# A hybrid attention and convolution layer on eight cores: keys transposed by their own projection and scaled by a spread row, front reordered, and the search's middle in a PSUM column

## The chip, the cores and the metric

The kernel runs on the 8 cores of one Trainium2 chip. Each core computes 128 of the 1024 tokens of the output (one block of queries), and every core computes keys and values for all 1024 tokens by itself; the cores exchange nothing. The time is the device time of the slowest core, in microseconds, for one execution.

## What is computed

One layer. The input is normed and modulated, projected, and sent through two branches: sparse attention, in which an indexer picks the 256 best keys of each query, and a convolution branch. Cut to what matters:

```python
mod = silu(c) @ w_ada + b_ada                      # shift, scale, gate
h = rmsnorm(x, g_pre) * (1 + scale) + shift
q, k, v, g_att, q_i, k_i, w_i, u_glu, g_conv = split(h @ w_in)
# sparse attention, per query t
iscore[t, s] = sum_h w_i[t, h] * relu(q_i[t, h] . k_i[s])      # 4 heads of 64, s <= t
sel = top_k(iscore, 256)
o = softmax(q . k[sel] / 8 - slope * distance) @ v[sel]        # 8 heads of 64, one shared k, v
# convolution branch
u = a * sigmoid(g);  y = causal_depthwise_conv(u, 31 taps) + b_dw
y = silu(layernorm(y)) @ w_pw2 + b_pw2
out = x + gate * rmsnorm(concat(o * silu(g_att), y * silu(g_conv)) @ w_out, g_post)
```

## The kernel before, in words

Everything is written out by hand, one instruction list for each engine, with semaphores between them; the order of the lines is the order on the engine. PE is the matrix engine, DVE the vector engine, ACT the scalar engine, POOL is GpSimd, SP issues the DMAs. All is float32 but for some operands of the indexer and the scores.

**Front.** The transposed input comes in 8 blocks of 128 features by 1024 tokens (`xt`). For block j, ACT scales the 192 columns of the weights of indexer key, key and value by `g1` (`scale_kv`, tile `kvp`), and PE multiplies with the block as the stationary operand, 8 matmuls of 192 columns (`project_x`), which gives tokens by features in PSUM. `g1` comes from the modulation's weights: `strip_rows(n)` multiplies a quarter of them by the conditioning vector, ACT keeps the row (`keep_row`), `strip_columns(n)` turns it into columns, and DVE makes two columns of `g1` (`scale_column`). ACT squares each block (`square_x`), DVE adds the squares (`add_square`), and PE sums them over features (`L584`). From these sums come the tokens' `rstd`. The core's own 158 tokens (`xown`, 30 of them a halo) have an `rstd` of their own: `sqo` and `sqs` are their squares, one matmul sums them (`L476`), and `rx_bc` is the root and its reciprocal, refined by `inverse_root`. Then ACT scales the projected tokens by `rstd` (tile `kvs`), PE turns the two keys (`transpose_keys`, `L547`, once here for the indexer and once later for attention), and ACT and DVE split the indexer's keys into `ki_hi` and `ki_lo`. Four quarters follow, each with `strip_rows`, `bias_rows`, `indexer_queries` (`L518`, which needs the own input `h` of two blocks, one made by DVE and one by ACT), `strip_columns`. POOL meanwhile prepares `ndm`, the distances with the causal mask.

**Search.** After the indexer's logits (`L627`) the four heads are added into `xs` on DVE, and DVE looks for each query's 256th largest score, bit by bit: 15 rounds on the upper half of the number, 16 on the lower. A round counts the keys whose digit is at least `cand` (`count`, `L1251`, 1024 columns), makes a step from the count (`L1265`) and adds it to `cand` (`L1267`); each waits for the one before. Between counts DVE does small parts of the other branch by tables of round numbers: `glu` at `U_ROUND`, `q_low` at `Q_ROUND`, `conv_sum` at `CONV_ROUND`, `conv_gate` at `GC_ROUND`.

**Beside the search.** PE multiplies the GLU input, the queries, the convolution's taps, the gate of the convolution; ACT and POOL compute the rest of the taps. `conv_sum` adds the two parts. From it PE's list goes on with `conv_mean` (`L664`), the gate's partial products, `conv_variance`, the 16 score products with the attention gate and `pointwise` among them, and `conv_half` (`L741`), the output product of the convolution half. ACT copies the scores to SBUF in the same order, and after the ninth copy it computes the sign of every score against the threshold.

**End.** DVE finishes the mask, adds it to each head's scores with the row maximum (`row_max`, `L1313`), ACT takes the exponent (`exps`), PE turns the probabilities (`turn`, `L755`) and multiplies by the values (`L776`) and by `w_out`.

## Time and profile before

| | us |
|---|---|
| median of 2 runs | 188.62 (188.46 to 188.78) |
| the profiled execution | 188.68 |
| its span, slowest core (core 1) | 186.9 |
| spans of the 8 cores | 182.2 to 186.9 |
| busy on core 1: PE, DVE, ACT, POOL | 162.4, 127.0, 94.2, 69.3 |

The profile is of one execution and shows one core at a time, core 1 unless another is named. The time lies 1.8 us above the span of the slowest core, which is what the program takes before its first and after its last instruction. A row of the chain of waits or of the timeline begins with its start in us from the span's start and its length in us. Ends of matmuls are modelled. PE's clock appears as the granted clock, 1.00 for 2.4 GHz and 0.50 for 1.2 GHz.

### The profile page before, as it was taken

The page shows a single profiled execution, that of the slowest core. Times are in us where ns is not written, and L with a number is a line of the kernel's source. Part 1 is how long each engine was busy: PE and PEld are TensorE (multiplying, and loading weights), DVE is VectorE, ACT ScalarE, POOL GpSimd, SP SyncE. Part 2 cuts the span into 40 slices and gives each one's busy share as a digit, 9 for nine tenths or more (in the row PEclk, how much of TensorE's full clock was granted, in tenths as well). Part 3 has the DMA queues.
Part 4 walks back from the last instruction along what each step waited for, and adds up shares of the span by engine and source line. Part 5 has one row for each costly group of instructions (what it writes and reads, how often), then busy time and mean ns, then how long its engine had stood idle before and what let it go on. Part 6 is the DMA issues. An engine that isn't in the chain of part 4 may idle for free.

```text
span 186.9 us, 3241 instructions; the slowest of 8 cores (182.2 to 186.9 us)
## 1 busy us (share of the span) xinstructions
PE 162.4 (87%) x1196; PEld 130.2 (70%) x1196; DVE 127.0 (68%) x271; ACT 94.2 (50%) x208; POOL 69.3 (37%) x111
## 2 busy tenths in 40 slices
PE   0159999998999799999999996799999988999850
PEld 0139789897767699999999996426579435877610
DVE  1400328586723268999999999899999989966232
ACT  3040446572533366588889622017776855774120
POOL 1999500000400104079988990201877700000020
PEclk9999999999589999999999999569999999999995
DMA  6999999999999999995999238000000194000003
GB/s 119 266 323 314 338 340 324 355 349 335 345 333 345 354 352 330 344 308 167 339 241 321 94 123 330 2 0 2 0 0 4 49 323 189 0 4 0 0 0 114
DMA packets 6351, 37.72 MB, mean 202 GB/s; under 512 B 704, under 2 KB 832, under 8 KB 3904
## 3 DMA queue, kind: packets, MB, share of 16 engines
q1 hardware_dynamic: 6336, 37.52, 60.5%
q8 instruction: 9, 0.15, 0.3%
q14 instruction: 6, 0.05, 0.1%
HBM read 36.99 MB, written 0.52 MB: 201 GB/s over the span
## 4 chain that ended last, share of the span: by engine, by line
DVE 44%; PE 38%; DMA 6%; ACT 4%; issue 4%; SPq 1%; DVEq 0%; POOLq 0%; POOL 0%; ACTq 0%
DVE tie L1251 22%; PE psum L460 12%; DMA xt<-x_t 6%; PE psum L437 4%; PE psum L786 4%; DVE small L1267 4%; DVE small L1265 4%; PE psum L776 3%; PE psum L755 3%; PE psum L518 2%; ACT sc L1033 2%; DVE sc L1313 2%; PE psum L547 2%; DVE tie L1291 2%; PE psum L452 1%
## 5 line engine op out<-in xcount | busy, mean ns | idle before, releaser
L460 PE MATMUL psum<-kvp,xt 128*128 128x192 f32 x128 | 25.4, 357 | 1.5 <-DMA xt<-x_t 1.4
L460 PEld LDWEIGHTS psum<-kvp,xt 128*128 128x128 f32 x128 | 23.0, 208 | 3.1 <-ACT kvp L835 1.9
L1407 POOL TENSOR_TENSOR yp<-yp,prod 128x256 f32<-128x256 f32 x32 | 24.2, 755 | 2.5
L923 ACT ACTIVATE prod<-u,colt 128x128 f32<-128x128 f32 x64 | 20.8, 392 | 1.6 <-POOL yp L1407 0.2
L1251 DVE TENSOR_SCALAR_CACHE_REDUCE tie<-lower,small 128x1024 f16<-128x1024 uint16 x16 | 20.4, 1278 | 0.5
L1251 DVE TENSOR_SCALAR_CACHE_REDUCE tie<-upper,small 128x1024 f16<-128x1024 int16 x15 | 19.2, 1277 | 0.4
L575 PEld LDWEIGHTS psum<-h,ag_w 128*128 128x128 f32 x128 | 17.5, 189 | 0.3
L575 PE MATMUL psum<-h,ag_w 128*128 128x158 f32 x128 | 17.7, 297 | 0.0
L1117 DVE TENSOR_TENSOR sqacc<-sqacc,sq 128x1024 f32<-128x1024 f32 x7 | 8.6, 1223 | 10.4 <-ACT sq L842 10.2
L1033 ACT ACTIVATE sc<-sc,small 128x1024 f32<-128x1024 f32 x8 | 9.2, 1149 | 8.9 <-DVE small L1315 8.8
L826 ACT COPY srow<-psum 128x256 f32<-128x256 f32 x8 | 3.0, 372 | 19.2 <-PE psum L437 19.2
L1379 POOL TENSOR_TENSOR diag_w<-colt 128x128 f32<-128x128 f32 x32 | 11.4, 395 | 3.2 <-DVE colt L1076 3.2
L437 PE MATMUL psum<-scale_w,c_pad 128*32 128x256 f32 x64 | 5.1, 447 | 8.5 <-DMA scale_w<-w_scale 8.5
L1453 POOL TENSOR_TENSOR small<-small 128x1 f32<-128x1 f32 x1 | 0.2, 193 | 32.5 <-ACT oq_junk L1058 32.5
L1384 POOL TENSOR_TENSOR ndm<-nd,xs 128x1024 f32<-128x1024 f16 x1 | 2.1, 2135 | 26.9 <-DVE xs L1148 26.9
L755 PEld LDWEIGHTS psum<-colt,sc 128*128 128x128 f32 x64 | 7.0, 140 | 5.2 <-ACT sc L1033 4.0
L755 PE MATMUL psum<-colt,sc 128*128 128x128 f32 x64 | 8.4, 276 | 1.9 <-ACT sc L1033 1.9
L1012 ACT ACTIVATE sc<-psum 128x512 f32<-128x512 f32 x16 | 8.8, 613 | 2.5 <-PE psum L720 2.5
L1313 DVE CUSTOM_DVE_ANT_0 sc<-sc,xsb 128x1024 f32<-128x1024 f32 x8 | 9.7, 1217 | 0.0
L437 PEld LDWEIGHTS psum<-scale_w,c_pad 128*32 128x32 f32 x64 | 1.9, 121 | 10.1 <-issue 9.6
L1092 DVE SCALAR_TENSOR_TENSOR small<-psum,small,colt 128x1 f32<-128x1 f32 x8 | 1.4, 212 | 10.8 <-PE psum L452 10.8
L776 PE MATMUL psum<-pt,v 128*64 128x128 f32 x128 | 7.9, 276 | 0.7 <-ACT pt L1040 0.7
(210 smaller groups left out, 363.1 us busy)
## 6 DMA issues: line engine op xcount, KB each, us to landing
scale_w<-w_scale SPq DMA_DIRECT2D x4, 1024.0 KB, 15.5
xt<-x_t SPq DMA_DIRECT2D x8, 512.0 KB, 19.5
shift_w<-w_shift SPq DMA_DIRECT2D x4, 1024.0 KB, 25.7
ag_w<-w_ag SPq DMA_DIRECT2D x4, 1024.0 KB, 23.1
gate_w<-w_gate SPq DMA_DIRECT2D x8, 512.0 KB, 9.3
wo<-w_out SPq DMA_DIRECT2D x2, 2048.0 KB, 9.0
q_w<-w_q SPq DMA_DIRECT2D x1, 2048.0 KB, 27.9
gc_w<-w_gc SPq DMA_DIRECT2D x1, 2048.0 KB, 19.0
```

The source lines that it names most:

```text
L437: ins = nc.tensor.matmul(psum[strip:strip + 32, STRIP_BANK[n], 0:QUARTER], c_pad[:, k, :], w[:, quarter, k, :], start=(k < 4), stop=(k >= 4))
L460: last = nc.tensor.matmul(psum[:, b // 2, (b % 2) * KV:(b % 2 + 1) * KV], xt[:, j, b * P:(b + 1) * P], kvp[:, j % 2, :], start=(j == 0 and ...
L575: ins = nc.tensor.matmul(psum[:, AG_BANK[b], 0:EXT], ag_w[:, b, k, :], h[:, k, :], start=(k == 0), stop=(k == KC - 1))
L755: last = nc.tensor.transpose(psum[:, 2 * (i % 2) + a, b * P:(b + 1) * P], sc[:, i, (4 * a + b) * P:(4 * a + b + 1) * P], ident)
L776: last = nc.tensor.matmul(psum[e * HD:(e + 1) * HD, O_BANK[p], 0:P], v[:, b, :], pt[:, (2 * p + e) % 4, b * P:(b + 1) * P], start=(b == 0) ...
L923: ins = nc.scalar.activation(prod[:, step % PRODS, c, :], u[:, 2 * pair + c, k:k + P], ACT.Copy, scale=col("w_dw", TAPS * (2 * pair + c) + k))
L1012: nc.scalar.activation(sc[:, n // 2, halves(n % 2)], psum[:, SCORE_BANK[n % 4], :], ACT.Copy, scale=2.0 ** (n // 2 + 1) * HD ** -0.5).then ...
L1033: nc.scalar.activation(sc[:, i, :], sc[:, i, :], ACT.Exp, bias=nb[:, i % 2:i % 2 + 1], scale=2.0 ** -(i + 1), accum_out=denom[:, i:i + 1]) ...
L1251: link(V.tensor_scalar(tie[:], digit, at_least, None, ALU.is_ge, ALU.add, accum_out=cnt))
L1313: link(V.tensor_tensor_reduce(out=sc[:, i, :], in0=sc[:, i, :], in1=xsb[:], scale=1.0, scalar=3.0 * NEG, op0=ALU.add, op1=ALU.max, accum_o ...
L1379: G.tensor_tensor(diagonal_of(n), ident, col("w_dw", TAPS * c + k).broadcast_to([P, P]), ALU.mult)\
L1407: add = G.tensor_tensor(yp[:, cs, :], yp[:, cs, :], part, ALU.add)
```

## The change

Keys. `project_x` now has the scaled weights as the stationary operand: two matmuls of 512 columns give the two keys, features by tokens, and two of 64 rows give the values, transposed. So the keys need no turning. Their `rstd` now has to lie along the free dimension: DVE multiplies the identity by `rstd` (tile `rstd_diagonals`, 128x512 twice), PE multiplies that by ones (`rstd_row`), ACT copies the two rows (`rstd_rows`), and DVE multiplies the keys by them (`scale_keys`). `ki_hi` is made by 4 copies of 64 partitions, `ki_lo` half by DVE and half by POOL, the attention keys' sum with their bias by POOL. The values are turned later (`turn_values`) and scaled and biased by POOL.

Front order. `kvp` has four buffers for two; the scalings of a pair stand together and ahead of the squares around them; the square sums stand ahead of the last block's value matmuls; DVE makes `g1` ahead of the addition beside it; the refinement of the own reciprocal goes to POOL; ACT's table for the square root is loaded at the start.

Search. `middle` is a column in PSUM bank 0 (the first score bank is now 6), scaled to the digit. The count takes it as a second tensor, broadcast; `doubled` is made ahead of the count and waits for nothing that the count does not; and one instruction makes the next middle from the count. The tables of round numbers are changed.

Three semaphores of loads and one of the gate rows are merged. The diff, cut to its core:

```diff
-U_ROUND = {1: 0, 3: 1, 5: 2, 8: 3}
+U_ROUND = {1: 0, 4: 1, 7: 2, 10: 3}
 Q_ROUND = {15: 0, 16: 1}
-CONV_ROUND = 20
+CONV_ROUND = 23
 GC_ROUND = 29
...
+                for a in range(2):
+                    nc.tensor.matmul(psum[:, BANK_KEYS + a, :], kvp[:, j % 4, 0:P], xt[:, j, halves(a)], start=(j == 0),
+                                     stop=(j == KC - 1))
+                if columns is not None:
+                    strip_columns(columns)
+                if j == KC - 1:
+                    square_sums()
+                for a in range(2):
+                    last = nc.tensor.matmul(psum[a * HD:(a + 1) * HD, BANK_VALUES, :], kvp[:, j % 4, P:KV],
+                                            xt[:, j, halves(a)], start=(j == 0), stop=(j == KC - 1))
+                last.then_inc(s_xp, 1)
+
+            def square_sums():
+
+                pe.wait_ge(s_sqa, KC - 1)
+                pe.wait_ge(s_g1, KC)
                 for b in range(TB):
-                    last = nc.tensor.matmul(psum[:, b // 2, (b % 2) * KV:(b % 2 + 1) * KV], xt[:, j, b * P:(b + 1) * P],
-                                            kvp[:, j % 2, :], start=(j == 0 and b % 2 == 0), stop=(j == KC - 1),
-                                            skip_group_check=True)
-                    if b == 3 and columns is not None:
-                        strip_columns(columns)
-                last.then_inc(s_xp, 1)
+                    last = nc.tensor.matmul(psum[:, BANK_COL, SSQ + b:SSQ + b + 1], sqacc[:, b * P:(b + 1) * P],
+                                            ones[:, 0:1], start=True, stop=True)
+                last.then_inc(s_sums, 1)
+
+            def rstd_row(a):
...
+                pe.wait_ge(s_spread, a + 1)
+                if a == 1:
+                    pe.wait_ge(s_vt, 2)
+                nc.tensor.matmul(psum[:, BANK_ROWS, :], ones[:], spread[:, 4 * a:4 * a + 4, :].rearrange("p b t -> p (b t)"),
+                                 start=True, stop=True).then_inc(s_rows, 1)
...
-            pe.wait_ge(s_sqa, KC - 1)
-            pe.wait_ge(s_g1, KC)
-            for b in range(TB):
-                last = nc.tensor.matmul(psum[:, BANK_COL, SSQ + b:SSQ + b + 1], sqacc[:, b * P:(b + 1) * P],
-                                        ones[:, 0:1], start=True, stop=True)
-            last.then_inc(s_sums, 1)
             strip_rows(4)
             strip_columns(4)
+            pe.wait_ge(s_vv, 1)
+            rstd_row(0)
             strip_rows(5)
-            pe.wait_ge(s_vv, 1)
-            transpose_keys(0, BANK_KVT, s_kvt)
+            rstd_row(1)
             bias_rows(0)
             indexer_queries(0)
...
+            nc.scalar.activation(vc, ident[:, 0:1], ACT.Sqrt)
...
             keep_row(1)
             square_x(1)
             scale_kv(2)
+            scale_kv(3)
             square_x(2)
-            scale_kv(3)
             keep_row(2)
             square_x(3)
+            scale_kv(4)
+            scale_kv(5)
             act.wait_ge(s_xo, 16)
             nc.scalar.activation(sqo[:], xown[:], ACT.Square).then_inc(s_sqo, 1)
-            scale_kv(4)
             square_x(4)
-            scale_kv(5)
             keep_row(3)
-            square_x(5)
             scale_kv(6)
-            square_x(6)
             scale_kv(7)
-            square_x(7)
             act.wait_ge(s_vv, 1)
             nc.scalar.activation(rx_bc[:], mu_own, ACT.Sqrt).then_inc(s_sqrt, 1)
+            square_x(5)
+            square_x(6)
+            square_x(7)
...
+            act.wait_ge(s_xp, KC)
+            nc.scalar.copy(values_t[:], psum[:, BANK_VALUES, :]).then_inc(s_vt, 1)
             keep_row(4)
-            act.wait_ge(s_xp, KC)
-            act.wait_ge(s_rstd, 1)
-            for b in range(TB):
-                nc.scalar.activation(kvs[:, b, :], psum[:, b // 2, (b % 2) * KV:(b % 2 + 1) * KV], ACT.Copy,
-                                     scale=rstd[:, b:b + 1]).then_inc(s_kvs, 1)
+
+            def keep_rstd_row(a):
+
+                act.wait_ge(s_rows, a + 1)
+                nc.scalar.copy(rstd_bc[:, halves(a)], psum[:, BANK_ROWS, :]).then_inc(s_vt, 1)
+
+            def ki_high(a):
+
+                act.wait_ge(s_kts, a + 1)
+                for p in range(2):
+                    nc.scalar.copy(ki_hi[p * HD:(p + 1) * HD, halves(a)], keys_t[0:HD, halves(a)]).then_inc(s_kih, 1)
+
+            keep_rstd_row(0)
             keep_row(5)
+            keep_rstd_row(1)
             own_input(1)
-            act.wait_ge(s_kvt, 1)
-            act.wait_ge(s_sums, 2)
-            nc.scalar.copy(ki_hi[:, halves(0)], psum[:, BANK_KVT, :]).then_inc(s_kih, 1)
+            ki_high(0)
             own_input(3)
             keep_row(6)
-            nc.scalar.copy(ki_hi[:, halves(1)], psum[:, BANK_KVT + 1, :]).then_inc(s_kih, 1)
+            ki_high(1)
             own_input(5)
             keep_row(7)
...
 
             scale_column(0)
             scale_column(1)
-            add_square(1)
             scale_column(2)
             scale_column(3)
+            add_square(1)
             add_square(2)
             scale_column(4)
             scale_column(5)
@@ -1128,20 +1166,35 @@
             dve.wait_ge(s_sqo, 1)
             V.tensor_reduce(sqs[:], sqo[:].rearrange("p k t -> p t k"), mybir.AxisListType.X, ALU.add).then_inc(s_sqs, 1)
             add_square(4)
+            own_variance()
             scale_column(6)
             scale_column(7)
-            own_variance()
+            dve.wait_ge(s_sqrt, 1)
+            V.reciprocal(rx_bc[:], rx_bc[:]).then_inc(s_rec, 1)
             add_square(5)
             add_square(6)
             add_square(7)
-            dve.wait_ge(s_sqrt, 1)
-            inverse_root(rx_bc[:], mu_own, own_tmp)
+            dve.wait_ge(s_root_own, 1)
+            V.tensor_tensor(xown[:], xown[:], rx_bc[:].rearrange("p (a t) -> p a t", a=1).broadcast_to([P, KC, EXT]),
+                            ALU.mult).then_inc(s_xn, 1)
             dve.wait_ge(s_sums, 2)
             V.tensor_scalar(ms, psum[:, BANK_COL, SSQ:SSQ + TB], 1.0 / D, EPS, ALU.mult, ALU.add).then_inc(s_ms, 1)
             dve.wait_ge(s_root, 1)
             inverse_root(rstd, ms, pw8, s_rstd)
-            V.tensor_tensor(xown[:], xown[:], rx_bc[:].rearrange("p (a t) -> p a t", a=1).broadcast_to([P, KC, EXT]),
-                            ALU.mult).then_inc(s_xn, 1)
+            dve.wait_ge(s_rstd, 1)
+            for a in range(2):
+                V.tensor_tensor(spread[:, 4 * a:4 * a + 4, :],
+                                ident.rearrange("p (b t) -> p b t", b=1).broadcast_to([P, 4, P]),
+                                rstd[:, 4 * a:4 * a + 4].rearrange("p (b t) -> p b t", t=1).broadcast_to([P, 4, P]),
+                                ALU.mult).then_inc(s_spread, 1)
+
+            def scale_keys(a):
+
+                dve.wait_ge(s_xp, KC)
+                dve.wait_ge(s_vt, a + 2)
+                V.tensor_tensor(keys_t[:, halves(a)], psum[:, BANK_KEYS + a, :], rstd_bc[:, halves(a)], ALU.mult)\
+                    .then_inc(s_kts, 1)
+
...
             own_input(0)
+            scale_keys(0)
+            scale_keys(1)
             own_input(1)
-            ki_low(0)
             own_input(2)
-            ki_low(1)
+            ki_low()
             own_input(3)
...
-                link(V.tensor_scalar(tie[:], digit, at_least, None, ALU.is_ge, ALU.add, accum_out=cnt))
-
-            count(xs[:], 0.0)
+
+            between_counts()
+            link(V.tensor_scalar(tie[:], xs[:], 0.0, None, ALU.is_ge, ALU.add, accum_out=cnt))
             link(V.tensor_scalar(sign, cnt, float(TOPK), 2.0, ALU.is_ge, ALU.mult))
             link(V.tensor_scalar(sign, sign, -1.0, None, ALU.add))
             V.tensor_scalar(upper[:], xs[:].bitcast(BF16)[:, 1::2], sign, 0.0, ALU.mult, ALU.add)
-            V.memset(cand, float(1 << 14))
+            V.memset(middle, 0.5)
...
                 rounds[0] += 1
-                count(digit, cand)
-                link(V.tensor_scalar(step_up, cnt, wanted, float(1 << bit), ALU.is_ge, ALU.mult))
-                back = (1 << bit) / 2 if bit else 1
-                link(V.tensor_scalar(out, cand, step_up, float(-back), ALU.add, ALU.add))
+                between_counts()
+                V.tensor_scalar(doubled, middle, 2.0, -0.5 if bit else -1.0, ALU.mult, ALU.add)
+                link(V.scalar_tensor_tensor(out=tie[:], in0=digit, scalar=0.5 ** (bit + 1),
+                                            in1=middle.broadcast_to([P, T]), op0=ALU.mult, op1=ALU.is_ge, accum_out=cnt))
+                link(V.tensor_scalar(out, cnt, wanted, doubled, ALU.is_ge, ALU.add))
 
             for bit in range(14, -1, -1):
-                search_bit(upper_int, bit, cand)
...
+            pool.wait_ge(s_rec, 1)
+            link(G.tensor_tensor(own_tmp, rx_bc[:], rx_bc[:], ALU.mult))
+            link(G.tensor_tensor(own_tmp, own_tmp, mu_own, ALU.mult))
+            link(G.tensor_scalar(own_tmp, own_tmp, -0.5, 1.5, ALU.mult, ALU.add))
+            G.tensor_tensor(rx_bc[:], rx_bc[:], own_tmp, ALU.mult).then_inc(s_root_own, 1)
             pool.wait_ge(s_nd, 16)
             pool.wait_ge(s_pen, 1)
             G.tensor_tensor(ndm[:], nd[:], xs[:], ALU.add).then_inc(s_ndm, 1)
+            pool.wait_ge(s_kts, 2)
+            pool.wait_ge(s_kih, 4)
+            G.tensor_tensor(ki_lo[0:HD, :], keys_t[0:HD, :], ki_hi[0:HD, :], ALU.subtract).then_inc(s_kilp, 1)
             for p in range(2):
                 pool.wait_ge(s_h[p], HC)
             G.tensor_scalar(h[:, :, 0:HALO], h[:, :, 0:HALO], col("halo"), None, ALU.mult).then_inc(s_halo, 1)
 
+            pool.wait_ge(s_halo, 1)
+            pool.wait_ge(s_kbc, 1)
+            G.tensor_tensor(kk[HD:P, :], keys_t[HD:P, :], kb[HD:P, :].broadcast_to([HD, T]), ALU.add).then_inc(s_kkp, 1)
...
-            pool.wait_ge(s_kbc, 1)
-            G.tensor_tensor(v[:], kvs[:, :, P:KV], vb[:].rearrange("p (a d) -> p a d", a=1).broadcast_to([P, TB, HD]), ALU.add)\
+            pool.wait_ge(s_vraw, 1)
+            link(G.tensor_tensor(v[:], v[:], rstd.rearrange("p (b d) -> p b d", d=1).broadcast_to([P, TB, HD]), ALU.mult))
+            G.tensor_tensor(v[:], v[:], vb[:].rearrange("p (a d) -> p a d", a=1).broadcast_to([P, TB, HD]), ALU.add)\
```

How the order changes on three engines. First ACT in the front, from the square of block 3 to the last square (`kvp` are the scaled weights, `sq` a block's squares, `sqo` the own squares, `rx_bc` the own root, `srow` a kept row). Before:

```order
L842 ACTIVATE sq<-xt 128x1024
L856 ACTIVATE sqo<-xown 128x1264
L835 ACTIVATE kvp<-kv_w,small 128x192
L842 ACTIVATE sq<-xt 128x1024
L835 ACTIVATE kvp<-kv_w,small 128x192
L826 COPY srow<-psum 128x256
L842 ACTIVATE sq<-xt 128x1024
L835 ACTIVATE kvp<-kv_w,small 128x192
L842 ACTIVATE sq<-xt 128x1024
L835 ACTIVATE kvp<-kv_w,small 128x192
L842 ACTIVATE sq<-xt 128x1024
L867 ACT_TABLE_LOAD
```

And now:

```order
L867 ACTIVATE sq<-xt 128x1024
L860 ACTIVATE kvp<-kv_w,small 128x192 x2
L883 ACTIVATE sqo<-xown 128x1264
L867 ACTIVATE sq<-xt 128x1024
L851 COPY srow<-psum 128x256
L860 ACTIVATE kvp<-kv_w,small 128x192 x2
L889 ACTIVATE rx_bc<-own_variance 128x158
L867 ACTIVATE sq<-xt 128x1024 x3
```

The own squares now stand behind two scalings, and the squares of blocks 5, 6 and 7 behind both scalings of the last pair and the own root.

Second PE at the end of the projection, with what each waits for. Before, `L460` is the projection and `L584` the square sums:

```order
L460 MATMUL psum<-kvp,xt 128x192 [waits landed_x7,kv_weights_scaled]
L460 MATMUL psum<-kvp,xt 128x192 x7
L584 MATMUL psum<-ones,sqacc 128x1 [waits g1_ready,squares_added]
L584 MATMUL psum<-ones,sqacc 128x1 x7
L437 MATMUL psum<-shift_w,c_pad 32x256 [waits landed_shift0,shift_row_ready]
```

And now, `L470` the keys, `L486` the square sums, `L477` the values, `L447` the rows of a shift quarter and `L495` the `rstd` rows:

```order
L470 MATMUL psum<-xt,kvp 128x512 [waits landed_x7,kv_weights_scaled]
L470 MATMUL psum<-xt,kvp 128x512
L486 MATMUL psum<-ones,sqacc 128x1 [waits g1_ready,squares_added]
L486 MATMUL psum<-ones,sqacc 128x1 x7
L477 MATMUL psum<-xt,kvp 64x512 x2
L447 MATMUL psum<-shift_w,c_pad 32x256 [waits landed_shift0,shift_row_ready]
L447 MATMUL psum<-shift_w,c_pad 32x256 x7
L462 MATMUL psum<-ones,srow 128x1 [waits mean_squares_ready,shift_row_ready]
L462 MATMUL psum<-ones,srow 128x1
L495 MATMUL psum<-rstd_diagonals,ones 128x512 [waits rstd_diagonals_ready,own_variance_ready]
```

The sums moved ahead of the values, so the values now wait with them for the last addition of squares; the turning of the keys has gone, and each `rstd` row stands around a group of shift rows.

Third POOL between the early diagonals and the own input's halo (`rx_bc`, `own_tmp` are the refinement, `ki_lo` the low part of the indexer's keys). Before:

```order
L1379 TENSOR_TENSOR diag_k<-colt 128x128 x16
L1384 TENSOR_TENSOR ndm<-nd,xs 128x1024
L1387 TENSOR_SCALAR h<-h,colt 128x8x30
L1391 COPY yp<-colt 128x512
L1393 MEMSET xsb 128x1024
```

And now:

```order
L1434 TENSOR_TENSOR diag_k<-colt 128x128 x16
L1438 TENSOR_TENSOR own_tmp<-rx_bc 128x158
L1439 TENSOR_TENSOR own_tmp<-own_tmp,own_variance 128x158
L1440 TENSOR_SCALAR own_tmp<-own_tmp 128x158
L1441 TENSOR_TENSOR rx_bc<-rx_bc,own_tmp 128x158
L1444 TENSOR_TENSOR ndm<-nd,xs 128x1024
L1447 TENSOR_TENSOR ki_lo<-keys_scaled,ki_hi 64x1024
L1450 TENSOR_SCALAR h<-h,colt 128x8x30
L1454 TENSOR_TENSOR kk<-keys_scaled,small 64x1024
```

POOL has six operations more before the search, one of them, `ki_lo`, among the quarters.

## Rows read from the trace of the kernel before

**Rows 1.** Spans and mean granted clock of two of the cores

```profile
core 1: 186.9 us, clock 0.951
core 3: 182.2 us, clock 0.985
```

**Rows 2.** The search and after it, from the chain that ended last: start, us, what

```profile
77.84 1.30 DVE tie L1251 x2
79.16 0.22 DVE small L1265
79.41 0.23 DVE small L1267
...
79.97 1.21 DVE tie L1251 x2
...
117.33 0.69 DVE yc L1224
```

**Rows 3.** Timeline from the convolution's sum on: start, us, what, idle before it

```profile
118.07 2.08 PE L664 MATMUL psum<-yc,ones 128*128 128x128 f32 x8 [2.78 <-DVE yc L1224]
...
146.79 5.39 PE L741 MATMUL psum<-wo,yt 128*128 128x512 f32 x12
...
153.05 1.09 PE L755 MATMUL psum<-colt,sc 128*128 128x128 f32 x8 [0.87 <-ACT sc L1033]
```

**Rows 4.** Projection at full clock, from the chain

```profile
36.07 6.61 PE psum L460 x40
```

**Rows 5.** Matmuls into half the array's columns, from the timeline

```profile
158.73 1.97 PE L776 MATMUL psum<-pt,v 128*64 128x128 f32 x32
```

**Rows 6.** Timeline of the front

```profile
28.18 1.25 ACT L856 ACTIVATE sqo<-xown 128x1264 f32<-128x1264 f32 x1
...
28.77 0.34 DVE L1092 SCALAR_TENSOR_TENSOR small<-psum,small,colt 128x1 f32<-128x1 f32 x2 [3.59 <-PE psum L452]
...
30.16 2.48 DVE L1129 TENSOR_REDUCE sqs<-sqo 128x158 f32<-128x1264 f32 x1
...
32.70 0.54 PE L476 MATMUL psum<-sqs,ones 128*128 128x158 f32 x2
...
36.36 0.46 ACT L835 ACTIVATE kvp<-kv_w,small 128x192 f32<-128x192 f32 x1 [0.73 <-DVE small L1092]
...
38.01 1.04 ACT L842 ACTIVATE sq<-xt 128x1024 f32<-128x1024 f32 x1
...
40.74 1.14 DVE L1102 RECIPROCAL rx_bc<-rx_bc 128x158 f32<-128x158 f32 x1 [0.26 <-ACT rx_bc L867]
...
42.51 1.84 PE L584 MATMUL psum<-ones,sqacc 128*128 128x1 f32 x16
...
44.46 0.17 DVE L1140 TENSOR_SCALAR small<-psum 128x8 f32<-128x8 f32 x1 [1.23 <-PE psum L584]
```

**Rows 7.** Timeline of the first quarter

```profile
48.10 2.27 DVE L1160 TENSOR_SCALAR h<-xown,small,shift_pad 128x158 f32<-128x158 f32 x1
48.14 2.13 POOL L1384 TENSOR_TENSOR ndm<-nd,xs 128x1024 f32<-128x1024 f16 x1 [26.94 <-DVE xs L1148]
...
52.87 1.16 PE L518 MATMUL psum<-h,qi_w 128*128 128x128 f32 x8
```

**Rows 8.** PE in two stretches of the front: length, busy (x records), granted clock, DMA share, GB/s

```profile
46.00:48.00 2.00, 2.00 (x16) 0.50 0.98 324
...
50.00:52.00 2.00, 2.00 (x22) 0.50 1.04 352
```

**Rows 9.** DVE groups by form: busy, mean ns of one | idle before

```profile
L1217 DVE TENSOR_TENSOR q<-psum,q 64x512 fp32r<-64x512 f32 x2 | 1.4, 690 | 0.1
L1303 DVE SCALAR_TENSOR_TENSOR gat<-gat 128x512 f32<-128x512 f32 x1 | 0.7, 682 | 0.0
```

**Rows 10.** Two unlinked copies from PSUM, from the timeline

```profile
63.15 0.16 DVE L1177 COPY small<-psum 128x1 f32<-128x1 f32 x1 [2.68 <-PE psum L508]
63.23 0.15 DVE L1178 COPY small<-psum 128x1 f32<-128x1 f32 x1
```

116 lines of the change are left out of this document (65 added, 51 removed).

## The prediction, made before the run

> **What bounds the kernel now.** I read the spans of the cores first [rows 1]: the slowest core, which sets the time, has the lower mean clock on PE, and a core with a higher clock is 4.7 us shorter. Then the chain of waits, in order of time. It has three parts: PE in the front, DVE through the whole search, and PE, ACT and DVE in the end. Taken alone it says that the search is the bound. A round starts every 1.82 us (77.84 to 79.16 for the count, 0.25 for each small operation) [rows 2], 31 times, 56 us. The third view tells otherwise: the timeline of PE beside the search. PE stands idle for 2.78 us and starts again at 118.07, when DVE has done `conv_sum` at 117.33 [rows 2, 3]. From there it is busy to the end of the first three parts of `conv_half` at 152.18 (146.79 and 5.39), and the first turn of probabilities starts at 153.05, after only 0.87 us of waiting [rows 3]. So two chains run side by side from 117.33 on, DVE's and PE's, and PE's is 0.87 us shorter. What DVE saves behind `conv_sum` is worth 0.87 us and no more; what it saves ahead of `conv_sum` counts in full, as far as the 2.78 us of idle PE and what PE itself saves allow.
>
> My sum is made against the profiled execution, 188.68 us (span 186.9 and 1.8 around it); the median of the runs is 188.62.
>
> **Search.** A count ahead of which stands something else takes 1.21 us (at 79.97), one that follows a small operation directly 1.30 [rows 2]; the second has to fetch a scalar that has just been written. The new count takes the middle as a second tensor and a constant scalar, so I price it at 1.21, plus the 0.03 until the next starts: 1.24. That its second tensor lies in PSUM costs nothing that I can see: 512 columns took 690 ns with one tensor from PSUM and 682 with both from SBUF [rows 9]. The dependent small operation stays at 0.25 [rows 2]. `doubled` is linked to nothing; two such copies from PSUM stood 0.08 us apart [rows 10]. Round: 1.24 + 0.25 + 0.08 = 1.57, against 1.82. Lower end 1.49: the small step without the second scalar's cost, 0.21, and `doubled` all but hidden, 0.04. Upper end 1.75: `doubled` shows its whole 0.15 [rows 10], and 0.11 more, the size of the scalar fetch (1.30 less 1.21, and a little), for two scalars at once and a column written to PSUM and read at once, which no row shows. I take 1.57, since all but the PSUM write has a row.
>
> The Trainium skill, "VectorE: DVE Perf Modes", section on the TRN2 errata, gives a Vector instruction with a PSUM source 120 fixed cycles and one with SBUF 58. At 0.96 GHz that is an estimate of 65 ns more for each, 130 ns a round; the two rows above differ by 8 ns, so the trace doesn't bear it out. By the page the round would be 1.70.
>
> Ahead of `conv_sum` there were 19 rounds, 34.6 us; with `CONV_ROUND` at 23 there are 22, and 22 x 1.57 = 34.5. So `conv_sum` comes where it came, 0.1 earlier. The 9 rounds behind it instead of 12 cost 14.1 instead of 21.8 us: DVE is done 7.7 us earlier, and of this the end sees 0.87. **Search: -1.0** (22 rounds at 1.49 to 1.75 give -2.7 to +3.0). A `glu` now comes up to 1.5 us later, and with it the taps on ACT and POOL; POOL's timeline shows the last of them added several microseconds ahead of `conv_sum`, which covers this.
>
> **Projection.** Before, 40 records of 192 columns took 6.61 us, 16 a block, so 2.64 [rows 4]. Now the keys are 4 records of 512 columns, at 5.39/12 = 0.45 each 1.80 [rows 3]. The values are 4 more into halves of the columns. Such halves run side by side: 32 records of 128 columns took 1.97 us, 62 ns each [rows 5], half of what 128 columns need (512 take 0.45, so 128 take 0.11). So they cost 0.9, a block 2.6 to 2.7: no gain and no loss. If they ran one after another, 0.9 a block, 7 us in all; row 5 excludes that.
>
> **Order of the front.** Two moves cost time. First the own squares: before, they started at 28.18 and took 1.25, their reduction started at 30.16 behind an addition and took 2.48, and PE's matmul followed at 32.70 [rows 6]. Now they stand behind the scalings 4 and 5, which need `g1` (from 28.77 [rows 6]): 29.1, plus 2 x 0.45, is 29.6 with the overlap, own squares to 30.9, reduction to 33.4. PE does its matmul at 33.4 instead of 32.70: +0.7 for all behind it. Second the squares 5 to 7: they stand behind the scalings 6 and 7, which wait for the last `g1` (scaling at 36.36 [rows 6]; now 0.7 later and 0.3 for the keys' 512 columns, 37.4), 0.9, and the own root, 0.35. So they start at 38.65 and end at 41.8 at 1.04 each [rows 6]. DVE's three additions start behind the reciprocal (1.14), at 39.85, and take 1.27 each: 43.7. PE reaches the sums at 42.2 and waits 1.5 us. Sums start at 43.8 instead of 42.51, mean squares at 45.75 instead of 44.46 [rows 6]: **+1.3**, although the sums were moved ahead of the values.
>
> From there to the first quarter's `indexer_queries`: `rstd` comes 1.46 us after the mean squares as before (six small steps on DVE and ACT of the kind that starts at 44.46 [rows 6]), 47.2; two DVE products of 0.69 by the row of 512 columns [rows 9], to 48.6. PE: values, shift rows, columns, `rstd` row 0 by 49.4, shift rows to 50.45, row 1 to 51.3 (2 records each, 0.9); ACT copies it by 52.0 and makes its `h` by 52.5. DVE makes the other `h` beside POOL's `ndm`. That one took 2.27 us because POOL held it (2.13) [rows 7]; it does again, to 51.9. The quarter ends at 53.1. Before it ended at 54.03 (52.87 and 1.16) [rows 7], but with PE at 0.50 of its clock, the 1.2 GHz, from 46 to past 52 us [rows 8]; half of that stretch, some 3.3 us, is what the clock cost, so at full clock it would have ended about 50.8 (an estimate). Like against like the new order then ends 2.3 later, 1.3 of it from the sums: the turning that is gone and the rows that replace it don't even cancel. With the half clock again over the same stretch, more of which is now waiting, I take 2.5 us for the clock, 55.6, that is **+1.6** to the quarter's end.
>
> **POOL's `ki_lo`.** It starts when the fourth `ki_high` is done, just ahead of DVE's `h` of the third quarter, takes about as long as `ndm`, 2.1 us [rows 7], and by the same row holds up that `h`, which PE needs 1 us into the quarter: **+0.9** (0 if it slips between two of them).
>
> The Trainium skill, "SBUF — State Buffer", section "Who interferes with whom" and the one above it, says that POOL and a DVE instruction in a two-port mode exclude each other for a whole instruction; by it too the sum has this 0.9. The rows of `h` and `ndm` agree (2.27 against 2.13), and the rule is of use because `scale_keys` and the new count, each with one SBUF tensor, stay free of it.
>
> The table load, the merged semaphores, the second copy on ACT for keys and values (some 0.6 us more) lie under PE's query product and POOL's taps; POOL's extra product for `v` (some 1.3 us) lies under ACT's `swish`, for which POOL waits there, and would delay `pointwise` by as much without it.
>
> **Sum.** 188.68 + 1.6 + 0.9 - 1.0 = **190.2 us**. A measurement of this kernel tells about 2%, 3.8 us, from no change.
>
> **Rivals.** (1) The search is the bound to the end: if PE's chain shrank as DVE's does, the 31 rounds give 7.8, and 188.7 + 2.5 - 7.8 = 183.4, faster. It decides from the point where PE's 34 us behind `conv_sum` wait for ACT or for POOL, which then gain with the search. For it speaks that the chain of waits runs through DVE from the first count to the mask [rows 2]; against it that PE is idle for only 0.87 us at its end [rows 3]. Chance 0.1. (2) No core falls to half clock in the front: the quarter ends at 53.1, 0.9 before the old one; with 0.9 for `ki_lo` and -1.0, 187.7, and 186.8 without `ki_lo`. Against it: PE now waits 1.5 us and then does sums of one column for 1.8, more of a lull than before the fall at 46. Chance 0.15. (3) The lull is longer and the low clock holds through both `rstd` rows: values, two groups of shift rows, two `rstd` rows and the columns, 5.3 us of work, all at double their time and no longer side by side with waits: 53.1 + 5 is 58.1, +4 on the quarter instead of 1.6, 192.6 in all. Chance 0.2. (4) The PSUM column is dear: written and read at once by two instructions, it brings the round to its upper end, 1.75, and 22 x 0.18 = +4.0 at `conv_sum` give 194.2, slower. The time passes the 2% from a round of 1.68 on. That is also the case in which the change doesn't do what it says, as a round is then hardly shorter. Chance 0.1. The fixed cycles of PSUM sources in the skill's page above would be this rival, at a round of 1.70 and 193.1 by its estimate. (5) Rounds of 1.50: -1.5, 188.7. Chance 0.05. The forecast has 0.4.
>
> **Range.** 186.5 to 193.8 leaves out the first and most of the fourth. The forecast's own range is 188.7 to 191.9. Faster by over 2% (under 184.9): rival 1, 0.1. Slower (over 192.4): rival 4 and half of rival 3, and a tail of the forecast, 0.23. Within: 0.67.
>
> **What the changed profile would show.** Count about 1.21 us at 1.57 from round to round; `conv_sum` 44 us after the first count; PE busy from `conv_mean` to `turn` with no wait for ACT, and ACT's sign no longer waiting for the threshold; PE waiting for the additions ahead of the sums, mean squares near 45.8; an `h` of 2 us beside `ndm` and one beside `ki_lo`; the first logits 2 to 3 us later. It would be wrong if the value halves ran one after another, if the additions were not late, or if the round missed 1.5 to 1.65.

## The result and the profile of the changed kernel

The changed kernel took **196.0 us** (median of 11 runs, 195.2 to 198.5), the kernel before 188.7 in the runs beside it. The ratio is 1.039, with a 95% interval of 1.035 to 1.043: slower. The prediction had 190.2 us with a range of 186.5 to 193.8, so the time lies outside it. The profiled execution has a span of 196.0 us, 9.1 us more than the 186.9 of [rows 1]. Some executions of each kernel are slow, because one core or the cores of one die show a lower clock than in the others; the ratios leave them out, the medians in us do not.

Span and mean granted clock of the slowest core:

```profile
core 6: 196.0 us, clock 0.927
```

Every core now has a low clock in the front. Before, one of the eight had none there (core 3, 0.985 in all [rows 1]), two lost 1.7 us to it and five 3.4 by the measure below; now the best core is at 0.956 in all, and all eight lose 3.4 or more.

**The front**, timeline of PE on core 6: start, us, what, idle before it. The first two lines are one block of the projection (keys, values), the third is what PE does next:

```profile
21.72 1.98 PE L470 MATMUL psum<-xt,kvp 128*128 128x512 f32 x4
23.63 1.08 PE L477 MATMUL psum<-xt,kvp 128*64 128x512 f32 x4
24.64 1.07 PE L447 MATMUL psum<-scale_w,c_pad 128*32 128x256 f32 x16
...
32.76 0.54 PE L507 MATMUL psum<-sqs,ones 128*128 128x158 f32 x2 [0.86 <-DVE sqs L1167]
...
43.02 2.24 PE L486 MATMUL psum<-ones,sqacc 128*128 128x1 f32 x16 [0.62 <-DVE sqacc L1155]
45.19 1.97 PE L477 MATMUL psum<-xt,kvp 128*64 128x512 f32 x4
...
50.40 2.05 PE L495 MATMUL psum<-rstd_diagonals,ones 128*128 128x512 f32 x2
...
62.99 1.16 PE L549 MATMUL psum<-h,qi_w 128*128 128x128 f32 x8 [1.17 <-DVE h L1214]
```

A block now takes 24.64 - 21.72 = 2.92 us: the keys 1.91 from start to start, the values 1.01. The values at 45.19 take 1.97, since PE is at half its clock there. PE waits 0.86 us for the own squares (`L507`) and 0.62 for the additions (`L486`), where it waited for neither before. The same stretch by windows: length, busy (x records), granted clock, DMA share, GB/s:

```profile
44.00:48.00 4.00, 4.00 (x25) 0.56 0.98 346
48.00:52.00 4.00, 3.51 (x18) 0.50 1.02 354
52.00:56.00 4.00, 4.00 (x24) 0.66 1.00 344
...
64.00:68.00 4.00, 3.75 (x33) 0.62 1.01 365
68.00:72.00 4.00, 3.01 (x25) 0.93 0.99 336
72.00:76.00 4.00, 4.00 (x16) 0.60 0.98 328
...
124.00:128.00 4.00, 0.88 (x4) 0.80 0.00 0
128.00:132.00 4.00, 4.00 (x22) 0.50 0.00 0
132.00:136.00 4.00, 4.00 (x30) 0.84 0.00 0
```

From these lines comes the measure that the rest uses: (1 - clock) times the length, summed. It says how much longer a PE that never waits takes; where PE waits, it says too much. Here it is 5.1 us between 44 and 56, 3.4 between 64 and 76, and 3.4 behind `conv_mean`. On the slowest core of the kernel before it was 3.4 in the front and 3.4 behind `conv_mean`.

**POOL in the front**, beside the third quarter, POOL's and DVE's timelines:

```profile
60.48 2.35 POOL L1447 TENSOR_TENSOR ki_lo<-keys_scaled,ki_hi 64x1024 fp32r<-64x1024 f32 x1 [9.44 <-ACT ki_hi L918]
```

```profile
60.74 2.19 DVE L1214 TENSOR_SCALAR h<-xown,small,shift_pad 128x158 f32<-128x158 f32 x1
```

That is what [rows 7] had (POOL and DVE hold each other up, a lock for short), at a new place; PE waits 1.17 us for it (last line of the front's fence).

**The search**, timeline of DVE, the last round ahead of `conv_sum`, and `conv_sum`:

```profile
124.73 0.16 DVE L1319 TENSOR_SCALAR small<-psum 128x1 f32<-128x1 f32 x1
124.81 1.21 DVE L1320 SCALAR_TENSOR_TENSOR tie<-lower,psum 128x1024 f16<-128x1024 uint16 x1
...
126.06 0.28 DVE L1322 TENSOR_SCALAR psum<-small 128x1 f32<-128x1 f32 x1
126.38 0.69 DVE L1278 TENSOR_TENSOR yc<-psum,yp 128x512 f32<-128x512 f32 x1
```

A round is 0.08 for `doubled`, 1.25 for the count, 0.32 for the step that writes the middle: 1.645 us from round to round, against 1.82 [rows 2]. `conv_sum` comes at 126.38, before at 117.33.

**Behind the search**, PE and then POOL:

```profile
127.12 2.08 PE L687 MATMUL psum<-yc,ones 128*128 128x128 f32 x8 [5.76 <-DVE yc L1278]
...
149.06 3.81 PE L708 MATMUL psum<-yc,pw_w 128*128 128x128 f32 x32 [1.07 <-POOL yc L1506]
```

```profile
141.22 1.04 POOL L1499 TENSOR_TENSOR v<-v,small 128x512 f32<-128x512 f32 x1
...
145.91 2.20 POOL L1505 TENSOR_TENSOR yc<-zt,yp 128x256 f32<-128x256 f32 x1 [0.48 <-ACT zt L1024]
```

PE now waits 5.76 us ahead of `conv_mean`, where it waited 2.78 [rows 3], and then for POOL ahead of the pointwise product. The last view, the shares of the chain that ended last, names another engine than before. First before, then now:

```profile
DVE 44%; PE 38%; DMA 6%; ACT 4%; issue 4%; SPq 1%; DVEq 0%; POOLq 0%; POOL 0%; ACTq 0%
```

```profile
PE 51%; DVE 30%; DMA 5%; ACT 5%; issue 4%; POOL 2%; SPq 1%; DVEq 0%; POOLq 0%; ACTq 0%
```

### The profile page after: what moved, and what is told of

It reads as the page before. It is cut to its first block, busy times and chain, and to the rows that moved or that the text cites. A ratio compares the mean times of both kernels' runs of the same rounds, so it can differ in the third digit from the quotient of the medians.

```text
span 196.0 us, 3008 instructions; the slowest of 8 cores (189.7 to 196.0 us)
## 1 busy us (share of the span) xinstructions
PE 166.6 (85%) x1076; PEld 114.6 (58%) x1076; DVE 127.2 (65%) x270; ACT 95.5 (49%) x207; POOL 80.0 (41%) x118
## 4 chain that ended last, share of the span: by engine, by line
PE 51%; DVE 30%; DMA 5%; ACT 5%; issue 4%; POOL 2%; SPq 1%; DVEq 0%; POOLq 0%; ACTq 0%
DVE tie L1320 13%; PE psum L470 6%; DMA xt<-x_t 5%; PE psum L447 4%; PE psum L810 4%; DVE psum L1322 3%; PE psum L800 3%; PE psum L477 3%; PE psum L517 3%; PE psum L549 3%; PE psum L779 3%; PE psum L765 3%; PE psum L747 3%; DVE sqacc L1155 2%; PE psum L708 2%
## 5 line engine op out<-in xcount | busy, mean ns | idle before, releaser
L1474 POOL TENSOR_TENSOR yp<-yp,prod 128x256 f32<-128x256 f32 x32 | 24.1, 755 | 2.5
L1320 DVE SCALAR_TENSOR_TENSOR tie<-lower,psum 128x1024 f16<-128x1024 uint16 x16 | 19.4, 1210 | 0.0
L470 PE MATMUL psum<-xt,kvp 128*128 128x512 f32 x32 | 17.6, 678 | 1.4 <-DMA xt<-x_t 1.4
L601 PEld LDWEIGHTS psum<-h,ag_w 128*128 128x128 f32 x128 | 18.3, 196 | 0.4
L601 PE MATMUL psum<-h,ag_w 128*128 128x158 f32 x128 | 18.5, 304 | 0.0
L1320 DVE SCALAR_TENSOR_TENSOR tie<-upper,psum 128x1024 f16<-128x1024 int16 x15 | 18.1, 1210 | 0.0
L470 PEld LDWEIGHTS psum<-xt,kvp 128*128 128x128 f32 x32 | 5.9, 206 | 10.3 <-issue 6.4
L447 PE MATMUL psum<-scale_w,c_pad 128*32 128x256 f32 x64 | 5.1, 447 | 7.2 <-DMA scale_w<-w_scale 7.2
L477 PE MATMUL psum<-xt,kvp 128*64 128x512 f32 x32 | 10.2, 723 | 0.0
L1376 DVE COPY pt<-psum 128x512 f32<-128x512 f32 x8 | 5.5, 690 | 5.9 <-PE psum L779 5.8
L1322 DVE TENSOR_SCALAR psum<-small 128x1 f32<-128x1 f32 x29 | 8.1, 280 | 1.1
```

Source lines behind the costliest of these rows:

```text
L447: ins = nc.tensor.matmul(psum[strip:strip + 32, STRIP_BANK[n], 0:QUARTER], c_pad[:, k, :], w[:, quarter, k, :], start=(k < 4), stop=(k >= 4))
L470: nc.tensor.matmul(psum[:, BANK_KEYS + a, :], kvp[:, j % 4, 0:P], xt[:, j, halves(a)], start=(j == 0), stop=(j == KC - 1))
L477: last = nc.tensor.matmul(psum[a * HD:(a + 1) * HD, BANK_VALUES, :], kvp[:, j % 4, P:KV], xt[:, j, halves(a)], start=(j == 0), stop=(j == ...
L601: ins = nc.tensor.matmul(psum[:, AG_BANK[b], 0:EXT], ag_w[:, b, k, :], h[:, k, :], start=(k == 0), stop=(k == KC - 1))
L1320: link(V.scalar_tensor_tensor(out=tie[:], in0=digit, scalar=0.5 ** (bit + 1), in1=middle.broadcast_to([P, T]), op0=ALU.mult, op1=ALU.is_ge ...
L1322: link(V.tensor_scalar(out, cnt, wanted, doubled, ALU.is_ge, ALU.add))
```

## The experiments

All kernels were also read by the same milestones on all eight cores. The table has medians over the cores, in us. "Front" is the time from the first projection to the first count, "low clock" the measure above for that stretch, "equal clock" the front less the low clock (core by core, then the median). The last two columns are the first count to `conv_sum`, and `conv_sum` to the last instruction.

| kernel | front | low clock | equal clock | to conv_sum | to the end |
|---|---|---|---|---|---|
| before | 59.9 | 3.4 | 56.9 | 44.0 | 68.6 |
| changed | 66.3 | 5.1 | 60.9 | 45.4 | 69.4 |
| e1, e2 (old front, new search) | 59.2, 59.9 | 1.7, 3.4 | 57.1, 57.0 | 45.4, 40.6 | 68.5, 67.3 |
| e3 (new front, old search) | 64.0 | 3.4 | 60.6 | 44.0 | 68.6 |
| e4 (changed, round 20) | 63.8 | 3.4 | 60.7 | 40.6 | 66.9 |
| e7 (POOL relieved) | 61.1 | 1.7 | 59.4 | 45.4 | 67.7 |
| e13 (order alone) | 61.3 | 1.7 | 59.9 | 45.4 | 69.2 |
| e9, e10 (both; with round 20) | 59.5, 59.2 | 0.0, 0.0 | 59.0, 59.0 | 45.4, 40.4 | 67.8, 66.2 |
| e11 (e2 with fillers) | 57.7 | 0.0 | 57.7 | 40.6 | 67.2 |
| e16 (e10, penalty moved, filler) | 58.4 | 0.0 | 58.4 | 40.4 | 66.2 |

Within one kernel the equal clock column varies by 0.9 us from core to core in the kernel before (56.5 to 57.4), while the front itself varies by 3.5. So it splits what the order of the work costs from what the clock costs. It assumes that PE is the bound of the front, and is an estimate to that degree.

Cores that had no low clock at all ahead of the first count need no such estimate. Here are three, of the kernel before (core 3), of the changed front in e4 (core 6) and of the repaired front in e9 (core 1). Each shows when the mean squares are read (the first line) and when the first count starts:

```profile
43.24 0.17 DVE L1140 TENSOR_SCALAR small<-psum 128x8 f32<-128x8 f32 x1 [1.24 <-PE psum L584]
69.69 1.22 DVE L1251 TENSOR_SCALAR_CACHE_REDUCE tie<-xs 128x1024 f16<-128x1024 f32 x1
```

```profile
44.92 0.16 DVE L1181 TENSOR_SCALAR small<-psum 128x8 f32<-128x8 f32 x1
73.14 1.22 DVE L1307 TENSOR_SCALAR_CACHE_REDUCE tie<-xs 128x1024 f16<-128x1024 f32 x1
```

```profile
44.81 0.17 DVE L1178 TENSOR_SCALAR small<-psum 128x8 f32<-128x8 f32 x1 [2.11 <-PE psum L486]
72.57 1.22 DVE L1309 TENSOR_SCALAR_CACHE_REDUCE tie<-xs 128x1024 f16<-128x1024 f32 x1
```

How long the first block takes differs from core to core (5.4 to 6.8 us), so I count from the start of the second, at 18.21, 18.18 and 19.84. The mean squares come 25.0, 26.7 and 25.0 us behind it, and the first count another 26.5, 28.2 and 27.8 us later. So at full clock the changed front is 3.5 us longer than the old one, half of it ahead of the mean squares; the repaired front is 1.3 us longer, all of it behind them. Counted the same way, the five cores of the kernel before with a low clock of 3.4 take 53.7 us where core 3 takes 51.5. There the 3.4 cost 2.2, and the equal clock of the kernel before, 56.9, is too low by about 1.

### Which half of the change costs the time

**e1**, the search alone in the kernel before:

```diff
+        middle = psum[:, 0, 0:1]
-                count(digit, cand)
-                link(V.tensor_scalar(step_up, cnt, wanted, float(1 << bit), ALU.is_ge, ALU.mult))
-                link(V.tensor_scalar(out, cand, step_up, float(-back), ALU.add, ALU.add))
+                V.tensor_scalar(doubled, middle, 2.0, -0.5 if bit else -1.0, ALU.mult, ALU.add)
+                link(V.scalar_tensor_tensor(out=tie[:], in0=digit, scalar=0.5 ** (bit + 1),
+                                            in1=middle.broadcast_to([P, T]), op0=ALU.mult, op1=ALU.is_ge, accum_out=cnt))
+                link(V.tensor_scalar(out, cnt, wanted, doubled, ALU.is_ge, ALU.add))
```

> The kernel before with the change's search alone: middle in a PSUM column of bank 0, doubled and one dependent step, the tables of glu and conv_sum of the change (conv_sum ahead of the 23rd round), the score bank moved from 0 to 6. The front is that of the kernel before. In the changed kernel a round took 1.645 us and conv_sum came 45.36 us after the first count, against 44.04. Theory (the front made the loss): the search costs 1.3 us ahead of conv_sum and gives back the 0.87 that PE still waited for behind it, so 188.7 + 1.3 - 0.9 = 189.1 us (188.2 to 190.5), no change by 2%. Rival (the search is the loss: its rounds only hide behind something else): 192 us or more. Rival (the search's 31 rounds are the bound and the changed front alone ate their gain): 31 x 0.175 = 5.4, so 183.5 us.

Measured: 189.7 us, ratio 1.004 (1.002 to 1.006). The theory holds; both rivals fall, the one in which the search is the loss and the one in which its rounds are the bound.

**e2**, the same with the old tables, `CONV_ROUND = 20`.

> As the run above, but with the old tables: conv_sum ahead of the 20th round and the glu steps where they stood. conv_sum then stands behind 19 rounds of 1.645 us instead of 22, 3.3 us earlier than in the kernel before (34.6 less 31.3), of which the 2.78 us for which PE was idle there can be used at once. DVE's whole search is 31 x 0.175 = 5.4 us shorter. Theory: the end moves by what PE was idle for, 2.8 us, and by the 0.87 at the end less what is hidden: 185.5 us (184.7 to 186.8). Rival (PE's chain behind conv_sum has other waits that take it up, or POOL's taps are late for it): 187.5 or more. Rival (the clock of PE rises because it waits less): below 184.5.

Measured: 183.7 us, ratio 0.972 (0.969 to 0.976), faster. That is more than the theory gave, and the rival on the clock is met. On every core the clock behind `conv_mean` stays at full speed up to 176 us, and PE waits for nothing ahead of it, so the gain isn't capped by the 2.78 and 0.87 us of idle PE. It is nearly the whole 5.4 us of the search: the chain's shares are DVE's again.

```profile
DVE 42%; PE 23%; DMA 16%; SPq 8%; issue 4%; ACT 3%; DVEq 0%; POOLq 0%; POOL 0%; ACTq 0%
```

**e3**, the changed kernel with the old search.

> The changed kernel with the search of the kernel before (cand in SBUF, two dependent steps, its tables of glu and conv_sum); the projection, the order of the front, ki_lo on POOL and the product of v on POOL are those of the change. Theory (the front made the loss): the first count starts 7.7 us later than in the kernel before and all behind it moves with it, 188.7 + 7.7 = 196.4 (194.8 to 197.4). Rival (the search made the loss, or the two halves only hurt together): 190 to 192.5.

Measured: four executions of 192.6 to 197.7 us, median 195.4; ratio 1.024 (1.017 to 1.031), which is 4.5 us. The median lies in the theory's range, the ratio gives 193.3, below it. Beside the new search the same front costs 6.3 us (196.0 against 189.7 of e1). So the front is the loss, with 4 to 7 us; its size varies with how many cores fall to the low clock. **e4**, the changed kernel with `CONV_ROUND = 20`:

> The changed kernel with one number undone: conv_sum stands ahead of the 20th round again instead of the 23rd. PE was idle for 5.76 us ahead of conv_mean in the changed kernel. Three rounds of 1.645 us are 4.9 us. Theory (PE's chain from conv_sum on sets the end): 196.0 - 4.9 = 191.1 us (190.5 to 192.8). Rival (DVE's rest of the search, ACT's sign and the mask take over as the bound behind it): 194 to 195.5, since the threshold itself comes no earlier. Rival (POOL's taps are not done by then): the gain is cut to what they allow, with DVE waiting at conv_sum.

Measured: 191.0 us, ratio 1.002 (0.997 to 1.006). The medians differ from the changed kernel's by 5.0 us, as the first theory has it, the ratios by 7.1 (1.039 against 1.002), and the last two columns of the table by 4.8 and 2.5. The second of these the theory had left out: with `conv_sum` earlier no core has a low clock behind `conv_mean`. One number in a table was worth 5 to 7 us of this change (e1 and e2 differ by 6.0): it had put `conv_sum` back by as much as the rounds had gained.

### What the wait ahead of conv_mean costs

**e5** and **e12** leave the wait and fill it, in the changed kernel with five, in e1's with three of these, behind waits for what they read and overwrite:

```diff
+                for _ in range(3):
+                    nc.tensor.matmul(psum[:, GATE_PART[0], :], ones[:], gate_w[:, 0, halves(0)], start=True, stop=True)
                 pe.wait_ge(s_ysum, 1)
```

> The changed kernel with five matmuls added on PE whose results nobody reads, 512 columns each into a free PSUM bank, where PE stands idle for 5.76 us ahead of conv_mean; conv_sum, its round and everything else stay. Two records of such a product took 0.94 us at full clock, so five fill 4.7 us of the wait. Theory (the wait costs twice, once as idle time and once through PE's clock, 0.54 and 0.60 over the 8 us behind it): the clock stays at full speed there, 3.4 us of loss disappear on every core, and the time falls from 196.0 to 192.6 us (192.0 to 194.0). Rival (the low clock behind the wait lies beside ACT's and POOL's steps and costs nothing): 195.5 to 196.5. Rival (the clock doesn't depend on what PE did before): the clock is 0.5 to 0.6 there as before.

e5's six executions lie between 191.0 and 213.6 us, and two of the seven of the kernel before beside them took 198.0 and 199.7, so it has no verdict. In the profiled one, cores 0 and 1 kept the full clock behind the search; there `conv_sum` to the end took 67.1 and 67.0 us, in the changed kernel 69.5 and 69.2.

> The kernel before with the new search and conv_sum ahead of the 23rd round (189.7 us; PE idle for 4.12 us ahead of conv_mean, and behind it at half clock for a loss of 3.4 us on seven cores), with three unread matmuls of 512 columns into a free bank in that wait, 2.8 us of work. conv_sum stays where it is. Theory (the wait costs a second time through PE's clock, and PE's chain sets the end): the clock is 1.00 behind conv_mean and the time falls by up to 3.4 us, to 186.3 to 187.5 us. Rival (ACT and POOL bound that stretch, not PE): 189 to 190 in spite of the full clock. Rival (more work on PE lowers the clock elsewhere): above 190.

Measured: 188.2 us, ratio 0.997 (0.995 to 1.000), 1.4 us less than e1. Behind the wait, core 6 of e1 and then of e12:

```profile
116.00:120.00 4.00, 0.46 (x2) 0.80 0.09 37
120.00:124.00 4.00, 4.00 (x20) 0.50 0.02 4
124.00:128.00 4.00, 4.00 (x33) 0.85 0.00 0
```

```profile
116.00:120.00 4.00, 2.43 (x10) 1.00 0.00 0
120.00:124.00 4.00, 4.00 (x38) 1.00 0.01 4
```

The clock stays up, on all eight cores, by matmuls that nobody reads. But only 1.3 of the 3.4 us reach the end (67.2 against 68.5). The rest PE spends waiting for POOL ahead of the pointwise product, 1.67 us on core 6 where e1 has 0.48:

```profile
139.03 3.81 PE L690 MATMUL psum<-yc,pw_w 128*128 128x128 f32 x32 [1.67 <-POOL yc L1446]
```

The size in the theory was too large, its mechanism holds.

### What the front costs

**e6** put back the order of the squares, but left the product of own inputs and own `rstd` ahead of the mean squares, where it now waited for POOL's refinement.

> The changed kernel with the old order of the squares: on ACT the squares 5 to 7 stand between the scalings 5 to 7 and the own squares ahead of scaling 4, and DVE adds in the order of the kernel before, with the own reciprocal behind the last addition. Projection, rows, ki_lo, the refinement on POOL and the search stay. In the changed kernel the mean squares were ready 33.25 us after the first projection, before 31.15. Theory (the order costs 1.3 us at the mean squares and the projection's longer records the rest): mean squares near 32, and 194.5 us (193.3 to 195.5). Rival (the order was all of the loss ahead of the mean squares): 193.5 or less. Rival (PE's projection is late anyway): no change, 195.5 to 196.5.

Measured: 194.9 us, ratio 1.038 (1.032 to 1.045). That lies in the theory's range, but not by its way. The square sums start 29.5 us after the first projection instead of 31.1, but the mean squares come 3.35 us behind them instead of 2.17, because DVE stands in that product: 32.8 in all, where the theory had 32. **e13** repairs that:

```diff
-            dve.wait_ge(s_root_own, 1)
-            V.tensor_tensor(xown[:], xown[:], rx_bc[:].rearrange("p (a t) -> p a t", a=1).broadcast_to([P, KC, EXT]),
-                            ALU.mult).then_inc(s_xn, 1)
             dve.wait_ge(s_sums, 2)
...
+            dve.wait_ge(s_root_own, 1)
+            V.tensor_tensor(xown[:], xown[:], rx_bc[:].rearrange("p (a t) -> p a t", a=1).broadcast_to([P, KC, EXT]),
+                            ALU.mult).then_inc(s_xn, 1)
             def scale_keys(a):
```

> The changed kernel with the old order of the squares on ACT and DVE and the product of own inputs and own rstd behind the rows' diagonals; POOL keeps its half of ki_lo and its place for v, conv_sum stays ahead of the 23rd round. Theory (the order of the squares delays the mean squares by 1.3 us and its lull brings the low clock between 42 and 58 us on most cores): from the first projection to the first count, less what the low clock cost, 60.8 - 0.4 = 60.4 us (the difference of the repaired kernel, 59.0, to the one with POOL alone relieved, 59.4), but no core is at 0.50 between 42 and 58 us, and the time is 191.5 us (190.5 to 193.0). Rival (the order matters at equal clock): 59.4 or less, and 190 us. Rival (POOL's ki_lo is the cause of all low clock): 194 or more.

Measured: 192.6 us, ratio 1.017 (1.014 to 1.020), 3.4 us less than the changed kernel. Equal clock 59.9, between theory and rival: the order costs 1.0 there. The mean squares come 1.8 us earlier, as early as in the kernel before, but the product of the own inputs now stands behind them and takes 0.8 of this back at the first quarter. No core is at a low clock between 42 and 58 us, where in the changed kernel five of eight were.

**e7** gives POOL's half of `ki_lo` to DVE, behind its last `h`, and lets POOL multiply `v` earlier. The last `h` also moves ahead of DVE's own half:

```diff
-            G.tensor_tensor(ki_lo[0:HD, :], keys_t[0:HD, :], ki_hi[0:HD, :], ALU.subtract).then_inc(s_kilp, 1)
+            V.tensor_tensor(ki_lo[0:HD, :], keys_t[0:HD, :], ki_hi[0:HD, :], ALU.subtract).then_inc(s_kilp, 1)
...
+            link(G.tensor_tensor(v[:], v[:], rstd.rearrange("p (b d) -> p b d", d=1).broadcast_to([P, TB, HD]), ALU.mult))
             pool.wait_ge(s_kept, 1)
```

> The changed kernel with two steps of POOL moved: the upper half of ki_lo is made by DVE behind its last h instead of by POOL beside the h of the third quarter, and POOL multiplies v by rstd ahead of its wait for the conv mean instead of between the normalized y and the activated one. The rest stays. In the changed kernel the h beside POOL's ki_lo took 2.19 us and PE waited 1.17 for it, and the pointwise product waited 1.07 for POOL. Theory: both waits go, 196.0 - 1.2 - 1.0 = 193.8 us (193.0 to 194.8), and the low clock between 60 and 76 us may go with the first of them (then 191 to 192.5). Rival (what is saved ahead of the search is taken up by PE's and DVE's other waits): 195 or more.

Measured: 194.7 us, ratio 1.030 (1.016 to 1.043), so against the changed kernel's 1.039 no difference is clear. The parts are clearer. The third quarter starts 2.74 us behind the second instead of 3.98, the equal clock falls by 1.5 us, and `conv_sum` to the end by 1.7. PE still waits 0.3 to 0.6 us for POOL ahead of the pointwise product instead of 1.1, as it does in e1 (0.2 to 0.9), which never had the extra product: about half of that wait came with the later `conv_sum`. The median of the cores moved by more than the slowest, which still had 6.8 us of low clock. **e9** does both:

> The changed kernel with all three steps of its front and of POOL put back: the squares in the order of the kernel before on ACT and DVE, the product of own inputs and own rstd behind the rows' diagonals instead of ahead of the mean squares, the upper half of ki_lo on DVE, v multiplied on POOL ahead of its wait for the mean. Projection, rstd rows and the new search with conv_sum ahead of the 23rd round stay. From the first projection to the first count, less what the low clock cost, the changed kernel took 60.8 us (median of its cores), with POOL relieved 59.4, the kernel before 56.9; with the old order of squares the square sums started 29.4 us after the first projection instead of 31.0. Theory (these three steps are most of the loss ahead of the search): 59.4 - 1.6 = 57.8 us, and the time is 189.5 us (188.2 to 191.0). Rival (the projection's longer records are the bound and take it up): 59 or more, and 191 to 193.5.

Measured: 188.3 us, ratio 0.997 (0.995 to 0.999). Equal clock 59.0, the rival's value, and yet the time is at the lower end of the theory's range: six of eight fronts have no low clock at all. What remains against the kernel before is 1.3 us by the cores shown above (2.1 by the equal clock), and it lies between the mean squares and the first quarter. The values of the last block, 1.0 us, now stand behind the sums, and PE waits 0.84 for the `h` that POOL's `ndm` holds up; the `rstd` rows cost 0.6 less than the turning of the keys with its wait. No run undid the projection by itself. **e10**, with `CONV_ROUND = 20`:

> The run above with conv_sum ahead of the 20th round. Theory (then DVE's search is the bound, as in the front of the kernel before with the new search, whose end came 108.6 us after the first count): 184.5 us (183.5 to 186.0), so the new projection is worth nothing beside the old one, 183.7. Rival (the new front is the better one once its steps are in order): below 183.0.

Measured: 181.7 us, ratio 0.963 (0.959 to 0.967), the rival's range. It beats e2 by 2.0 us, with a front that is 2 us longer at equal clock (0.6 to 1.2 on cores without any low clock, seven of e10 against five of e2 and e1, counted from the second block); it lacks the low clock, and it is 1.1 us shorter behind `conv_sum`.

### The low clock and its cover

**e8** and **e11** fill PE's waits in the old front with matmuls of 256 columns, the first at the columns and the second group of shift rows, the second also ahead of the query bias:

```diff
             strip_rows(4)
+            filler(256)
             strip_columns(4)
+            filler(256)
+            filler(256)
             strip_rows(5)
...
+            filler(256)
+            filler(256)
             for n, i in enumerate(HEADS):
```

> The fastest version so far (the front of the kernel before with the new search and conv_sum ahead of the 20th round, 183.7 us) with three matmuls of 256 columns added on PE in the front, whose results nobody reads: one ahead of the columns that wait 0.49 us for ACT, two ahead of the second group of shift rows that waits 0.92 us for its weights. Theory (PE's lull in the front brings the low clock that costs the slowest core 3.4 us): no core falls to 0.5 between 42 and 56 us, and the time falls to 181 to 182.5 us. Rival (the lull is that of the eight products of one column, which this doesn't fill): the clock falls as before and the time is 183.5 to 184.5.

Measured: 182.9 us, ratio 0.975 (0.966 to 0.984), between theory and rival and not clear of e2. Between 42 and 58 us the clock was low on five of eight cores in e2, here on none; behind 61 us it is low on six, in e2 on four.

> The kernel before with the new search, conv_sum ahead of the 20th round, and the three unread matmuls in the front (182.9 us), with two more of 256 columns ahead of the products that wait 0.98 us for DVE's low part of the queries. There the clock fell to 0.50 behind the wait on 6 of 8 cores (a loss of 1.7 us, on the slowest core 3.4). Theory (the lull brings the fall): the fall is gone or shorter and the time is 181.0 to 182.2 us. Rival (the fall comes from the products of one column and narrow groups ahead of it): 182.5 to 184.

Measured: 181.4 us, ratio 0.959 (0.957 to 0.962): no core has a low clock ahead of 170 us. The fillers cost 0.7 us by the equal clock (57.7 against 57.0), but 0.2 against cores without a low clock: mean squares to first count 26.65, in e1 26.44 on three cores.

**e15** moves the penalty, and with it POOL's `ndm`, behind the first `h`:

```diff
-            V.tensor_scalar(xs[:], nd[:], 0.0, NEG, ALU.is_gt, ALU.mult).then_inc(s_pen, 1)
             own_input(0)
+            V.tensor_scalar(xs[:], nd[:], 0.0, NEG, ALU.is_gt, ALU.mult).then_inc(s_pen, 1)
```

> The repaired kernel with conv_sum ahead of the 20th round (181.7 us), with DVE's step that makes the penalty of the mask moved from ahead of the first h to behind it, so that POOL's ndm, which waits for it, no longer runs beside that h. There h took 2.28 us beside an ndm of 2.14, elsewhere 0.36, and PE waited 0.84 us for it. Theory (the lock costs what PE waits): h 0.36 us, the first quarter 0.84 us earlier, and 180.9 us (180.4 to 181.5). Rival (ndm now holds up the second h or scale_keys by as much): 181.5 to 182.5.

Measured: 183.6 us, ratio 0.969 (0.966 to 0.973), slower than e10. Yet the lock was gone: the first `h` in e10 and in e15.

```profile
49.85 2.28 DVE L1215 TENSOR_SCALAR h<-xown,small,shift_pad 128x158 f32<-128x158 f32 x1
```

```profile
49.02 0.36 DVE L1213 TENSOR_SCALAR h<-xown,small,shift_pad 128x158 f32<-128x158 f32 x1
```

The equal clock is 0.6 us shorter, but six of eight cores are at a low clock behind 62 us, in e10 one. Neither the theory nor the rival had that. **e16** and **e17** fill the wait ahead of 62 us, in e15's kernel and in e10's.

> The repaired kernel with conv_sum ahead of the 20th round and the penalty behind the first h (183.6 us), with two unread matmuls of 256 columns on PE ahead of the products that wait 0.99 us for DVE's low part of the queries. Theory (that wait brings the fall behind 62 us, 1.7 us on six cores and 3.4 on the slowest): the clock stays at full speed there on all cores, and the first count comes 58.4 us after the first projection; with the 1.8 us less that the best core of that run showed, 181.2 us (180.4 to 182.0). Rival (the fall is shifted, not removed): 182.5 or more.

> The repaired kernel with conv_sum ahead of the 20th round (181.7 us) with the same two unread matmuls, and the penalty where it was, so that POOL still holds up the first h. Theory: only one core of eight had a low clock in that front, so little is left to gain: 181.6 us (180.9 to 182.3), and the run with the penalty behind h is 0.5 us faster, its 58.4 against 59.0 us up to the first count. Rival (the fillers delay the logits by what they take): 182.3 or more.

Measured: e16 180.6 us, ratio 0.956 (0.953 to 0.959); e17 181.3 us, ratio 0.959 (0.956 to 0.962). Core 6 of e15 and then of e16 behind the wait:

```profile
64.00:66.00 2.00, 2.00 (x8) 0.50 0.84 258
66.00:68.00 2.00, 2.00 (x7) 0.50 1.07 360
```

```profile
64.00:66.00 2.00, 2.00 (x12) 1.00 0.93 315
66.00:68.00 2.00, 2.00 (x15) 1.00 1.00 336
```

Both theories hold, and the lock's price shows once the clock no longer covers it: 0.7 us (the first quarter ends 7.90 us behind the mean squares in e16, 8.51 in e17). e16 is the fastest version, 8 us ahead of the kernel before.

### What the PSUM column is for

**e14**: the middle in an SBUF column of e10.

```diff
-        middle = psum[:, 0, 0:1]
+        found, doubled, tiny, middle = (scratch(1) for _ in range(4))
```

> The repaired kernel with conv_sum ahead of the 20th round (181.7 us), with the middle of the search in an SBUF column instead of a PSUM column; nothing else changes. In PSUM the round takes 1.645 us, of which 0.32 from the start of the step that writes the middle to the next instruction, where a step that wrote to SBUF took 0.25. Theory (writing the column to PSUM costs the 0.07): round 1.575, 31 x 0.07 = 2.2 us less in DVE's search, 179.6 us. Rival (a count with both its tensors in SBUF is slower, or is held up by POOL's two-tensor steps beside it): count 1.3 us or far more beside POOL, 183 us or more. Rival (the place of the middle makes no difference): 181.7 us.

Measured: 200.4 us, ratio 1.057 (1.054 to 1.061), 18.7 us slower than e10. Both theories on the round fall, the rival on POOL holds. DVE and POOL groups of e14: busy, mean ns of one | idle before:

```profile
L1321 DVE SCALAR_TENSOR_TENSOR tie<-lower,small 128x1024 f16<-128x1024 uint16 x16 | 24.0, 1503 | 0.0
L1323 DVE TENSOR_SCALAR small<-small 128x1 f32<-128x1 f32 x30 | 8.2, 273 | 1.1
```

```profile
L1472 POOL TENSOR_TENSOR yp<-yp,prod 128x256 f32<-128x256 f32 x32 | 35.7, 1115 | 2.5
```

and the same two of e10:

```profile
L1322 DVE SCALAR_TENSOR_TENSOR tie<-lower,psum 128x1024 f16<-128x1024 uint16 x16 | 19.4, 1210 | 0.0
```

```profile
L1473 POOL TENSOR_TENSOR yp<-yp,prod 128x256 f32<-128x256 f32 x32 | 24.2, 755 | 2.5
```

With both tensors of the count in SBUF, POOL's taps take 1115 ns instead of 755. ACT, which makes the products that POOL adds, waits for POOL; DVE then waits 5.59 us for ACT ahead of `q_low` and 5.21 for POOL ahead of the convolution's sum, and `conv_sum` comes 52.1 us after the first count instead of 40.4. Another 6.8 us are lost behind it (73.0 to the end instead of 66.2), which wasn't taken apart. The step that writes the middle takes 273 ns to SBUF and 280 to PSUM, so the place is not what makes it longer.

## Why the prediction was wrong

Its sum, step by step, on the slowest core of each kernel, in us:

| step | predicted | measured |
|---|---|---|
| first projection starts | 0 | -1.3 |
| front at equal clock | +2.3 and +0.9 | +3.9 |
| low clock in the front | -0.8 | +5.1 |
| first count to `conv_sum` | -0.1 | +1.3 |
| behind `conv_sum` | -0.9 | 0.0 |
| together | +1.5 | +9.0 |

On the cores without any low clock the front is 3.5 longer, not 3.9; the clock then accounts for about 5.4, since its measure overstates what the kernel before lost to it.

**Two chains side by side: right, but not the cap.** e1, e2 and e12 move the one or the other and the time follows: rounds that are 5.4 us shorter in all give 5.1 us with `conv_sum` at round 20 and nothing at round 23. The prediction allowed ahead of `conv_sum` no more than the 2.78 us of idle PE and what PE itself saves, and behind it 0.87. It left out that an earlier `conv_sum` also removes the low clock behind that wait, and that a later one, as here, keeps it. The wait grew to 5.76; e1, with the same rounds and the old front, waits 4.12, so 1.3 of the 3.0 us come from where `conv_sum` stands and the rest from what PE no longer does ahead of it.

**The step that failed most: "With the half clock again over the same stretch ... I take 2.5 us for the clock".** The clock was low in two stretches, between 44 and 56 us, through both `rstd` rows (2.05 us for the first), and again between 64 and 76. The prediction also overrated what the old stretch had cost: 3.3 us, half of its length, although PE waited within it. From the mean squares to the end of the first quarter core 1 took 9.57 us and core 3, at full clock, 7.19, so 2.4. The first of the two stretches is the prediction's third rival, whose +4 on the first quarter's end stands against a measured +4.6, counted from the first projection. The second fall was in no case. It follows PE's wait of 1.17 us for the locked `h` and one of 0.99 for the queries; e7, which has only the second, had 1.7 us there on all cores instead of 3.4 to 5.1.

**Projection: "a block 2.6 to 2.7: no gain and no loss".** The halves did run side by side, but the keys took 1.91 instead of 1.80 and the values 1.01 instead of 0.9, 2.92 for a block that nothing interrupts, against 2.64 by [rows 4]. A record is 0.48 us from start to start there; why the same form ran at 0.45 in [rows 3] no run shows. Blocks with a group of columns between keys and values lose less, 3.26 against 3.15. From the start of the second block to the end of the last, without the sums, e9 took 24.1 us and the kernel before 23.1: a loss of 1.0, not of 8 times 0.28. It doesn't show in the mean squares, because the sums moved ahead of the last values; it shows behind them. As no run undid the projection alone, its share rests on the timelines.

**Order of the front: mean squares "+1.3".** Counted from the first projection they came 2.1 later (33.25 against 31.15 us), from the second block 1.8. The mechanism was right in both its steps: PE waited 0.86 us for the own squares, predicted at 0.7, and 0.62 for the additions, predicted at 1.5. With the order back (e9, e13) both waits are gone and the mean squares come when they came before. From them to the end of the first quarter the forecast had 7.35 us at full clock (45.75 to 53.1), and the changed kernel took 7.71 on its three cores that had it; the kernel before took 7.19.

**POOL's `ki_lo`: "+0.9".** The lock came where it was placed, 2.19 us beside 2.35, and PE waited 1.17. e9 and e13, which up to there differ by it alone, are 1.25 us apart at the start of the third quarter. e7 shows 1.5 at equal clock. The rule on the shared port in the Trainium skill, "SBUF — State Buffer", section "Who interferes with whom", which the prediction cited for this term, is borne out a second time and far more strongly by e14: it names DVE instructions with two SBUF inputs, and the count became one when the middle went to SBUF. The same lock was also predicted for `h` of the first quarter. There it was missed: `h` took 0.38 us, since its columns came only when `ndm` was nearly done. In e10 it is met (2.28 us), and e16 against e17 prices it at 0.7.

**Round of 1.57: 1.645.** Count and `doubled` came as priced, 1.25 and 0.08; the step with two scalar columns took 0.32 instead of 0.25. By e14 that isn't the PSUM write (273 ns against 280). Most likely it is the second scalar, which no run isolates. By the 120 fixed cycles for a PSUM source against 58 that the Trainium skill, "VectorE: DVE Perf Modes", section on the TRN2 errata, states, the round would have been 1.70, an estimate of 65 ns more for each such source. e14's counts in their undisturbed rounds took 1.22 us with SBUF alone and those of e10 1.21 with PSUM, so the trace again shows nothing of it.

**Behind `conv_sum`: "POOL's extra product for v lies under ACT's swish".** It didn't. POOL's activated half then ran late and beside a DVE step (2.20 us, while the same form took 0.73), and PE waited 1.07; with the product elsewhere the stretch is 1.7 us shorter (e7), which is more than the 0.9 that the sum had as a gain. Half of that wait stays in e7 and stands in e1 too, so it belongs to the later `conv_sum` and not to the product.

**Open.** What decides whether the clock falls behind a given wait isn't settled. Cores of one kernel that do the same work differ in it, and e15 has it on six cores, e10 on one, with the same wait of 0.99 us. Shown is that it follows waits together with narrow matmuls, and that filling them removes it (e8, e11, e12, e16).

## What to carry to other kernels

When a dependent chain gets faster, move with it what hangs in its middle by position: one round number that had been tuned to the old speed was worth 5 to 7 us here. Compare two fronts at equal clock first and the clock apart from it, core by core; best of all, compare cores that have no low clock. A wait of 1 us on PE can cost 1.7 to 3.4 behind it by the measure used here, and a few unread matmuls in it are cheap cover. Look for what a longer step costs at the next place where another engine waits for it, not by its length times its count. Before a DVE step gets a second tensor from SBUF, look at what POOL does beside it, and keep one of the two in PSUM.

## What the runs showed of the hardware that was not expected

- PE's clock fell to 0.50 at waits as short as 0.49 us (the kernel before, core 1, at 45.8 us) when narrow products stood around them, on some cores and not on others; with the waits filled it stayed at 1.00 on all eight up to the search and beyond (e11, e16).
- A `scalar_tensor_tensor` over 1024 columns with a broadcast column from SBUF as its second tensor slowed POOL's additions of 256 columns from 755 to 1115 ns, and single counts rose to 2.70 us; with the column in PSUM neither was slowed.
- POOL's small steps of 128x158 took 1.20 to 1.38 us beside DVE's additions of two SBUF tensors in the changed kernel, and 0.34 to 0.52 behind them in e9 and e10.
